# Eight v groups of a sample mixer moved from the query into scan and attention, and the gather ring and weight blocks placed on 256 byte boundaries

### Which function is being tuned?

```python
def peer(x, w_q, sub_keys, u_tab, v_tab):
    ...
    best, pos = lax.top_k(cand, PEER_TOPK)
    idx = jnp.take_along_axis(cand_idx, pos, axis=-1).reshape(t, PEER_HEADS * PEER_TOPK)
    gate = jax.nn.softmax(best, axis=-1).reshape(t, PEER_HEADS * PEER_TOPK)
    ...
    def block(args):
        xb, ib, gb = args
        act = jax.nn.gelu(jnp.einsum('ted,td->te', jnp.take(u_tab, ib, axis=0), xb).astype(f32),
                          approximate=False)
        w = (gb * act).astype(x.dtype)
        return jnp.einsum('te,ted->td', w, jnp.take(v_tab, ib, axis=0))

def trunk_layer(x, mod, p, ssd_h0, gdn_h0, kv_ctx):
    ...
    y = jnp.concatenate([y_ssd, y_gdn, y_fn, y_att], axis=-1) @ p['w_out']
    x = x + g1 * y
    h2 = rmsnorm(x, p['norm2_w']) * (1.0 + sc2) + sh2
    x = x + g2 * peer(h2, p['peer_w_q'], p['peer_keys'], p['peer_u'], p['peer_v'])
    return x, ssd_state, gdn_state, kv_out
```

### What was edited?

In SAMPLE_WEAVE eight of the query's 16 v groups move: three to the scan, one to the point behind the attention's preparation (attp), and two to each of the two attention tiles. Within the query, two of the three groups ahead of the first top-16 go, and one of the three at its first point. In the buffers' order, a small tensor of 128 bytes per partition (dte), then the ring of gathered rows and the weight blocks, now stand ahead of the constants, by which the ring and the blocks begin on 256 byte boundaries.

```diff
 SAMPLE_WEAVE = {
     ...
-    "scan": ([0, 0, 1, 0, 1, 0, 1, 0], 1), "fnet": ([], 1), "attp": ([1], 1), "att0": ([0, 1, 1], 0), "att1": ([0, 1, 1], 0),
-    "query": ([3] + [0, 1, 1, 1] * 4, 1), "topk0": ([3], 0), "topk1": ([1], 0)}
+    "scan": ([0, 1, 1, 1, 1, 0, 2, 0], 1), "fnet": ([], 1), "attp": ([1], 2), "att0": ([0, 2, 2], 0), "att1": ([0, 2, 2], 0),
+    "query": ([2] + [0, 0, 0, 1] * 2 + [0, 0, 1, 1] * 2, 0), "topk0": ([3], 0), "topk1": ([1], 0)}
...
+        dte = sb("dte", [P, 2, 16])
+        ring = sb("ring", [P, RING, D])
+        wring = sb("wring", [P, WRING, DC, WB])
         cst = sb("cst", [P, sum(w for _, w in CW.values())])
...
-        wring = sb("wring", [P, WRING, DC, WB])
...
-        ring = sb("ring", [P, RING, D])
...
-        dte = sb("dte", [P, 2, 16])
```

### What did one profiled run look like?

How to read it: one execution, slowest core, us unless ns; L and a number is a source line. 1 busy time by engine, 2 the same in 40 slices (tenths; PEclk the granted TensorE clock), 3 DMA queues, 4 the chain that set the end, 5 groups by cost and what they waited for, 6 DMA issues and landing times.

```text
span 2788.8 us, 28083 instructions
## 1 busy us (share of the span) xinstructions
PE 1765.4 (63%) x10274; PEld 1079.2 (39%) x10274; DVE 1650.5 (59%) x4093; ACT 377.6 (14%) x901; POOL 1459.8 (52%) x1540
## 2 busy tenths in 40 slices
PE   6977667878974111079888786787990000088887
PEld 5856556646633111044243375654650000011111
DVE  2516899841499898942116398863299999900000
ACT  3222221112111000011111121112110000000000
POOL 0000554342546676767665554334355777767674
PEclk9989788878996556589999898887995555599999
DMA  9487797565979999999999898657797999999998
GB/s 393 170 323 278 305 412 284 201 233 200 352 297 405 410 409 411 409 365 408 402 413 411 313 413 325 219 198 263 273 378 300 410 410 409 409 409 409 386 409 335
DMA packets 249208, 959.36 MB, mean 344 GB/s; under 512 B 32368, under 2 KB 33648, under 8 KB 231280
## 3 DMA queue, kind: packets, MB, share of 16 engines
q0 software_dynamic: 221184, 805.40, 74.3%
q1 hardware_dynamic: 19584, 142.62, 12.8%
q10 hardware_dynamic: 8304, 9.56, 1.0%
HBM read 955.11 MB, written 2.36 MB: 343 GB/s over the span
## 4 chain that ended last, share of the span: by engine, by line
DVE 26%; DMA 22%; PE 20%; POOL 20%; issue 8%; ACT 3%; ACTq 1%; SPq 0%; POOLq 0%; DVEq 0%
POOL sb_ring L542 20%; PE pb L565 14%; DMA sb_ring<-in_peer_u,sb_idxu 12%; DVE sb_ring L1967 8%; DMA sb_ring<-in_peer_v,sb_idxT 8%; PE pv L565 5%; DVE sb_i16u L1847 2%; DVE sb_big L1516 1%; DVE sb_xe L1843 1%; PE pb L568 1%; DVE sb_big L1653 1%; ACT sb_big L1090 1%; DMA sb_ring<-in_w_mod_blocks 1%; DVE sb_big L1911 1%; DVE sb_big L1907 1%
## 5 line engine op out<-in xcount | busy, mean ns | idle before, releaser
L542 POOL DMA_INDIRECT sb_ring<-in_peer_u,sb_idxu x768 | 728.1, 948 | 772.4 <-DVE sb_idxT L1935 290.9
L542 POOL DMA_INDIRECT sb_ring<-in_peer_v,sb_idxT x768 | 731.5, 952 | 532.4 <-PE pv L565 260.0
L1967 DVE CUSTOM_DVE_ANT_0 sb_ring<-sb_ring,pv 128x1024 f32<-128x1024 f32 x768 | 910.8, 1219 | 52.7 <-DMA sb_ring<-in_peer_u,sb_idxu 35.8
L565 PE MATMUL pv<-sb_ring,sb_wcol 128*32 128x512 f32 x3072 | 651.1, 639 | 82.0 <-DMA sb_ring<-in_peer_v,sb_idxT 76.2
L565 PE MATMUL pb<-sb_hT,sb_wring 128*128 128x256 f32 (+1 forms) x1920 | 376.4, 357 | 50.9 <-ACT sb_big L1090 27.4
L565 PEld LDWEIGHTS pb<-sb_hT,sb_wring 128*128 128x128 f32 x1920 | 324.0, 204 | 119.2 <-issue 65.8
L565 PEld LDWEIGHTS pv<-sb_ring,sb_wcol 128*32 128x32 f32 x3072 | 125.4, 113 | 542.9 <-DMA sb_ring<-in_peer_v,sb_idxT 359.0
L568 PE MATMUL pb<-sb_cst,sb_dots 128*128 128x128 f32 x6 | 2.6, 425 | 423.4 <-DVE sb_dots L1973 423.4
L565 PE MATMUL pb<-sb_big 128*128 128x128 f32 (+2 forms) x1888 | 237.7, 289 | 34.2 <-DVE sb_big L1650 22.7
L565 PEld LDWEIGHTS pb<-sb_big 128*128 128x128 f32 (+1 forms) x1888 | 225.2, 199 | 54.8 <-DVE sb_big L1650 29.7
L1981 DVE COPY sb_accv<-pv 128x512 f32<-128x512 f32 x12 | 8.3, 690 | 350.4 <-PE pv L565 345.9
(11 more groups left out here) (234 smaller groups left out, 1641.8 us busy)
## 6 DMA issues: line engine op xcount, KB each, us to landing
sb_ring<-in_w_mod_blocks SPq DMA_DIRECT2D x38, 1024.0 KB, 8.5
sb_wring<-in_w_in_blocks SPq DMA_DIRECT2D x34, 1024.0 KB, 8.0
sb_wring<-in_w_q_blocks SPq DMA_DIRECT2D x26, 1024.0 KB, 8.9
sb_wring<-in_w_out_blocks SPq DMA_DIRECT2D x14, 1024.0 KB, 8.0
sb_ring<-in_peer_u,sb_idxu POOLq DMA_INDIRECT x768, 12.7
sb_ring<-in_peer_v,sb_idxT POOLq DMA_INDIRECT x768, 9.1
sb_wring<-in_w_mod_blocks SPq DMA_DIRECT2D x10, 1024.0 KB, 7.1
sb_ring<-in_w_in_blocks SPq DMA_DIRECT2D x6, 1024.0 KB, 17.3
```

The source lines that it names most:

```text
L542: pool.indirect_dma_start(ring[:, j, :], None, a["tab_" + kind][l_of(q)], bass.IndirectOffsetOnAxis(ap=of, axis=0)).then_inc(rows_in[j], 16)
L565: return nc.tensor.matmul(out, lhsT, rhs, start=start, stop=stop)
L1967: dve.tensor_tensor_reduce(out=row, in0=row, in1=pv[:, :, :].rearrange("p a b -> p (a b)"), scale=1.0, scalar=0.0, op0=ALU.mult, op1=ALU.a ...
```

### How long did it take before?

| | |
|---|---|
| median of three runs | 2789.02 us (2784.93 to 2792.48) |
| the profiled execution, its span | 2790.62 us, 2788.8 us |
| PE, DVE, ACT, POOL busy | 63%, 59%, 14%, 52% |
| mean DMA rate | 344 GB/s |
| indirect gathers | 768 of u, 768 of v |

### What did the forecast say?

The prediction took the gather rate to bound the long expert stretches, with GpSimd's 1.245 us per issue as floor. 2789 - 31 (gathers) + 7 (weave, both mixers) = 2765 us, less a guessed 3 gives 2762 us, range 2738 to 2794.

### What happened to the run time?

Run time went down by 0.62%.

The changed kernel takes 2777.02 us (median of 10 runs, 2769.87 to 2785.41), the kernel before 2793.9 us beside it. The ratio is 0.9938, 95% interval 0.9919 to 0.9956: some 17 us faster. The profiled execution has a span of 2773.3 us.

The account below looks back on a forecast made before the run.

Parts of the forecast that it names:

- The long gather stretches: Expert-only stretches: 920 of 1,024 gathers fall from 1.28 us, the DMA's time, to GpSimd's 1.245 us per issue, 31 us less.
- The forecast's sign of room above 410: At the kernel's start, with other targets, single microseconds moved 442 to 457 GB/s, so 410 need not be the engines' ceiling.
- the author's assumption: In the long gather stretches, the rows' misplaced start costs the few per cent missing from the DMA's rate.
- Query: Second sample mixer: of three v groups of 1.85 us before VectorE's first top-16 one stays, 3.7 us less; others give nothing.
- Scan and attention: Each sample mixer: one more group of 3.57 us behind each attention tile, 7.1 us more; the others hide behind VectorE.
- The sum: Whole kernel: 2789 - 31 + 7 = 2765 us, with a guessed 3 us more gained 2762 us.
- The guess: In the mixers: less waiting for rows may give 3 us more, taking 2765 to 2762 us.
- The other side: Whole kernel: row start costs nothing, 410 GB/s stay, moved groups cost 7 us per mixer net, 2803 us; slower given 0.11.

### Why the direction was right and the sizes were half right

The main cause of the measured outcome is the start of the ring of gathered rows. With the new order of the buffers alone and the old weave the kernel took 2754.8 us against 2794.1 before (ratio 0.9873); with the same order but the ring 128 bytes past a multiple of 256 it took 2791.8 (0.9999). The new weave alone made the kernel slower, 2810.5 us (ratio 1.005). The change has both, 2777.0 us against 2793.9 beside it. With the right start the DMA moves queued rows at 420 GB/s and not 410.

- **The long gather stretches, forecast at 31 us less.** Right in size and in cause, with luck in where the gain stops. The forecast took 1.28 us a gather as the DMA's time with a misplaced row, and GpSimd's 1.245 us per issue as the floor. Measured: 410 GB/s became 420, and the stretches that gather for sample tiles became 16.2 and 15.8 us shorter, 32.0 together. In the u gathers of the last one GpSimd no longer waited for a buffer. In the prompt mixer of layer 1 it still did, 58 times between 860 and 1160 us, with gathers queued (12.6 us to landing), and there too the engines moved 420 GB/s. So the DMA's own rate ends where GpSimd's issue does (421); the forecast did not have this second limit, and by these two rates a faster issue would have brought next to nothing, an estimate. The forecast's sign of room above 410, single microseconds at 442 to 457 GB/s early in the kernel, was none: the changed kernel has up to 447 in the same place and holds 420. That the start of the rows costs the missing few per cent was the author's assumption. It held, at 2.4%: 420 GB/s with the ring on a boundary, 409 to 410 with it 128 bytes past one. What in the transfer costs that, no run shows. No long stretch of gathers here came above 421, and what holds them there was not tried.
- **The weight blocks.** The change put them on a boundary too, and the forecast priced nothing for that. Right: with the ring alone on a boundary the kernel took 2758.0 us, with both 2754.8, inside the spread of their runs.
- **Query, forecast at 3.7 us less a sample mixer.** About right, by the path it named: two of TensorE's groups ahead of VectorE's first top-16 were taken out. Output stage to top-k became 6.1 and 4.2 us shorter, 5.9 and 4.0 of it ahead of that first top-16. From there on VectorE still needs 23.4 us a quarter, and the groups taken from behind it gave nothing (95.4 and 95.5 us before, 95.3 and 95.3 after).
- **Scan and attention, forecast at 7.1 us more a sample mixer: the term that was mis-sized.** The step was to put one more group per attention tile on the path at 3.57 us and to let the other six hide behind VectorE. Measured with the weave alone, the stretch grew by 12.0 and 12.5 us; on the new layout it is 15.0 and 10.1 us longer with the new weave than with the old. The six do not hide. In the changed kernel the rows don't come fast enough: 80 gathers at 1.245 us are 99.6 us, while the stretch with the old weave and its 48 gathers took 96.9 and 99.9; the chain of waits runs through GpSimd's issues; and with TensorE's work for eight of the groups nearly taken out the stretch stayed at 110.6 and 109.8. TensorE has no gaps for them either: with eight groups of the old weave multiplied twice and not a gather more the stretch grew from 96.9 and 99.9 us to 111.6 and 111.5. So relief of one cost alone would not have brought the time back, of TensorE's by measurement, of the rows' by inference from that run. The granted clock differs between these runs, and with the old weave it goes with lengths of 96.9 to 102.7 us, so each of these growths is known to some 5 us.
- **The sum.** Forecast -31 + 7 - 3 (a guess) = -27, measured -17 by the medians, inside the range. By the profiles, which differ by 15.5 us, the gather stretches gave 32.0, scan and attention took 9.2 and 8.1, and output stage to top-k gave 6.1 and 4.2. The guess, mixers that wait less for rows, had the wrong sign: VectorE's work on the prompt tile's u rows in the two sample mixers became 3.1 and 5.2 us longer (below), and the start 1.2.
- **The other side, forecast as 2803 us if the start of a row costs nothing.** The new weave on the old layout took 2810.5 us, so the price of that side was about right; its condition doesn't hold, as the ring on a boundary or 128 bytes past one makes 2754.8 or 2791.8 us.

### What carries over to other kernels?

Where a stream of DMAs of a few KB holds a constant rate for long, look at where its buffers begin: here a tensor of 128 bytes ahead of the ring was worth 37 us (2791.8 without it, 2754.8 with it). Before work is moved to a stage that looks idle, count two things there: the time of the engine that does it, and the time in which its operands can be brought; here 80 gathers at 1.245 us already filled a stage of 100 us. When one limit is lifted, look for the next close by: behind the DMA's 1.28 us a gather stood its own rate with the right start, GpSimd's 1.245 us, and VectorE, busy 264 of 270 us in the changed kernel's last u stretch. A change of two parts should be timed part by part: the better half of this one, alone, is 22 us faster than the whole.

### What did the runs show that was not expected?

The u groups of the second sample mixer (VectorE's products with the gathered u rows, woven into its first stages) take longer when the ring begins on a boundary: 285.1, 285.4 and 285.2 us in the changed kernel, with the layout alone and with the ring alone, 279.9, 279.5 and 279.6 us in the kernel before, with the weave alone and with the ring at 128. TensorE's granted clock in it (a mean, as a share of full speed) was 0.84 in the first three and 0.86 in the others, its busy time 212.7 to 214.3 us against 206.4 to 208.5. For the layout alone, then the ring at 128:

```profile
1539.20:1824.60 285.40, 212.66 (x1202) 181.89 (x1202) 241.30 (x442) 66.24 (x138) 126.07 (x132) 0.84 0.76 290
```

```profile
1563.20:1842.70 279.50, 206.41 (x1202) 176.73 (x1202) 241.32 (x441) 66.25 (x138) 125.79 (x132) 0.86 0.79 296
```

With eight groups doubled or narrowed, on the aligned ring too, it took 283.5 and 282.8 us at 0.84 and 0.85. So the aligned ring goes with a lower clock and some 3 to 5.5 us here; why was not tried and stays open. In the first sample mixer the same stretch took between 272.4 and 279.6 us, in no order that follows the layout. Scan and attention of that mixer, with the old weave, have two lengths, 97 us at a granted clock of 0.81 (the layout alone, the ring at 128) and 102 to 103 at 0.73 (before, the ring alone), whatever the layout.
